# A router in split rows, and the routing of the last group placed between pieces of its product

**Profile.** The page is one execution under the profiler, slowest core; times in us unless marked ns, Lnnn a source line. Parts: engine busy times, 40 slices in busy tenths (PEclk is TensorE's granted clock), DMA queues, the critical chain, the costliest instruction groups (busy, mean ns, idle before and its releaser), DMA issues.

```text
span 2220.2 us, 38717 instructions
## 1 busy us (share of the span) xinstructions
PE 2070.8 (93%) x12300; PEld 1795.2 (81%) x12301; DVE 1382.7 (62%) x2341; ACT 954.4 (43%) x1446; POOL 601.1 (27%) x600
## 2 busy tenths in 40 slices
PE   8989999999999649999999999999999999999990
PEld 4656778788878539899899999998998999989980
DVE  4342266776687757665666666676666666666644
ACT  3231022122122225554555555555555555555534
POOL 3000012443443521321232232323222322223214
PEclk9999999999999869999999999999999999999995
DMA  7795233434342357867787787888777878878826
GB/s 277 258 270 172 84 119 135 138 118 150 122 142 91 134 168 249 253 204 231 211 258 232 223 245 243 232 261 249 234 239 210 256 228 244 263 226 246 241 69 208
DMA packets 149488, 451.38 MB, mean 203 GB/s; under 512 B 43488, under 2 KB 45536, under 8 KB 145248
## 3 DMA queue, kind: packets, MB, share of 16 engines
q1 hardware_dynamic: 98592, 277.59, 39.2%
q0 software_dynamic: 50848, 173.14, 26.9%
HBM read 337.50 MB, written 117.78 MB: 205 GB/s over the span
## 4 chain that ended last, share of the span: by engine, by line
PE 87%; DVE 4%; issue 3%; DMA 2%; ACT 2%; DVEq 1%; ACTq 0%; POOL 0%; POOLq 0%; SPq 0%
PE ps L980 34%; PE ps L840 16%; PE ps L1008 15%; PE ps L783 4%; PE ps L968 3%; PE ps L825 3%; PE ps L1016 3%; PE ps L881 2%; PE ps L798 2%; PE ps L749 1%; PE ps L868 1%; DMA xch<-x 1%; PE ps L973 1%; ACT L1225 1%; DVE fin_r L1731 1%
## 5 line engine op out<-in xcount | busy, mean ns | idle before, releaser
L1008 PE MATMUL ps<-wd_hi,hidT 128*128 128x512 f32 x1056 | 293.0, 402 | 0.4 <-ACT hidT L1231 0.4
L1513 DVE TENSOR_TENSOR wd_lo<-wraw,wd_hi 128x1024 fp32r<-128x1024 f32 x132 | 161.6, 1225 | 156.7 <-ACT wd_hi L1184 153.0
L1008 PEld LDWEIGHTS ps<-wd_hi,hidT 128*128 128x128 f32 x1056 | 190.0, 188 | 36.3 <-ACT hidT L1231 0.8
L1513 DVE TENSOR_TENSOR wu_lo<-wraw,wu_hi 128x1024 fp32r<-128x1024 f32 x132 | 160.7, 1219 | 52.6 <-ACT wu_hi L1184 48.9
L980 PE MATMUL ps<-mxT_hi,wg_hi 128*128 128x256 f32 (+2 forms) x1056 | 163.5, 298 | 30.2 <-issue 26.9
L980 PEld LDWEIGHTS ps<-mxT_hi,wg_hi 128*128 128x128 f32 x1056 | 145.5, 192 | 43.9 <-issue 31.5
L1134 ACT CAST xt_hi<-ps 128x256 fp32r<-128x256 f32 x128 | 41.4, 375 | 323.1 <-PE ps L825 323.1
L1513 DVE TENSOR_TENSOR wg_lo<-wraw,wg_hi 128x1024 fp32r<-128x1024 f32 x132 | 161.1, 1222 | 29.4 <-ACT wg_hi L1184 29.3
L1872 POOL DMA_INDIRECT sums<-yrow_a,ent_now x33 | 58.3, 1768 | 421.6 <-DVE yrow_a L1589 364.9
L980 PE MATMUL ps<-mxT_lo,wg_hi 128*128 128x256 f32 (+2 forms) x1056 | 158.9, 293 | 0.0
L980 PE MATMUL ps<-mxT_hi,wu_lo 128*128 128x256 f32 (+2 forms) x1056 | 157.2, 291 | 0.0
(11 more groups left out here) (267 smaller groups left out, 4121.3 us busy)
## 6 DMA issues: line engine op xcount, KB each, us to landing
wraw<-expert_w_gate SPq DMA_DIRECT2D x132, 512.0 KB, 5.4
wraw<-expert_w_up SPq DMA_DIRECT2D x132, 512.0 KB, 5.8
wraw<-expert_w_down SPq DMA_DIRECT2D x132, 512.0 KB, 4.3
xch<-x SPq DMA_DIRECT2D x16, 1024.0 KB, 8.8
first_stage<-ych SPq DMA_DIRECT2D x16, 1024.0 KB, 8.9
yt<-first_stage SPq DMA_DIRECT2D x16, 1024.0 KB, 4.9
w_out_s<-fourier_w_out SPq DMA_DIRECT2D x4, 1024.0 KB, 9.2
w_in_s<-fourier_w_in SPq DMA_DIRECT2D x1, 4096.0 KB, 21.7
```

Source lines behind the costliest of these rows:

```text
L1008: mm = nc.tensor.matmul(psY[h], hidT[:, l, c, t * P:(t + 1) * P], wd[r][:, c, cols], start=(i == c == 0), stop=(i == 2 and c == FC - 1))
L1513: nc.vector.tensor_tensor(piece(1, j), wraw[:, j % SLOTS, :], piece(0, j).bitcast(F32), ALU.subtract).then_inc(wlo_ok, 1)
```

**Timings so far.**

| what | value |
|---|---|
| time, median of 3 runs | 2222.4 us (2217.44 to 2226.54) |
| time of the profiled execution | 2222.27 us |
| its span in the profile | 2220.2 us |
| TensorE (PE) busy | 2070.8 us, 93% of the span |
| VectorE (DVE) busy | 1382.7 us, 62% |
| ScalarE (ACT) busy | 954.4 us, 43% |
| from 289 to 672 us (groups 1 to 12 about): PE, DVE, ACT busy | 383.0, 275.9, 90.9 us of 383 |
| the same stretch: granted clock of TensorE | 1.00 |
| from 737 to 770 us (the last group): PE busy, granted clock | 23.8 us of 33, 0.77 |
| waits of TensorE for the router's operands, 290 to 705 us | 2.0 us in 12 times |

**Computes.**

```python
def fourier_mixer(x, w_in, w_out):
    u = (x @ w_in).reshape(B, S, N_FOURIER_GROUPS, FOURIER_GROUP_DIM)   # S = 4096, 4 groups of 256
    f = jnp.fft.fft2(u.astype(jnp.float32), axes=(1, 3), norm='ortho').real
    return f.reshape(B, S, D_MODEL).astype(x.dtype) @ w_out             # D_MODEL = 1024

def grouped_moe(h, w_router, b_router, w_gate, w_up, w_down):
    scores = jax.nn.sigmoid((xt @ w_router).astype(jnp.float32))        # 4096 x 32
    sel = (scores + b_router.astype(jnp.float32)).reshape(T, N_GROUPS, EXPERTS_PER_GROUP)
    group_score = lax.top_k(sel, TOP_K)[0].sum(-1)
    group = jnp.argmax(group_score, axis=-1)
    in_group = jnp.take_along_axis(sel, group[:, None, None], axis=1)[:, 0]
    _, local = lax.top_k(in_group, TOP_K)                               # TOP_K = 2
    ...
    # every token goes to its two experts: silu(x @ w_gate) * (x @ w_up) @ w_down, weighted by its gates

def reference(...):
    y = fourier_mixer(x, fourier_w_in[j], fourier_w_out[j])
    x = layer_norm(DEEPNORM_ALPHA * x + y, ln_g[i, 0], ln_b[i, 0])
    y = grouped_moe(x, router_w, router_b, expert_w_gate[i], expert_w_up[i], expert_w_down[i])
    x = layer_norm(DEEPNORM_ALPHA * x + y, ln_g[i, 1], ln_b[i, 1])
```

**Change tried.** The router's operands become split in the same way as those of the products. The turned rows are kept as a high part (hT[0], written by ScalarE as before, now rounded) and a low part (hT[1], a subtraction on VectorE, turn_lo, in front of rows_cross). The router's weights are split once, at the start, and lie side by side (rw2, 2 x 32 columns), so that a matmul of either part of the rows gives 64 rows of partial results in psL; turn_scores adds the two halves while it turns them, with a matmul against two stacked identities (halves), and the sigmoid follows it. The router of group g - 2 now stands between the two halves of the cross product of group g. A turn waits for the low part where it waited for the high part of the bank's last user. The second stage's operands yt and m2s have one buffer in place of two (their room goes to the low parts), and each is loaded once the second stage of the group before is done. In the last group the product into psP is cut into passes, with the router, the turning of scores and the ranks between them. ScalarE copies psL to scT ahead of the turn, and the scores have two buffers in turn (sc2).

The diff, cut to its core:

```diff
--- before.py
+++ after.py
...
-        hT_t = at("hT", 176, 2 * D)
+        hT_t = [at("hT_hi", 176, 2 * D, F32R), at("hT_lo", 152, 2 * D, F32R)]
         lng, lnb = at("lng", 184, D), at("lnb", 188, D)
 
...
@@ -505,6 +509,14 @@
         def last_bank(jj):
             return psX[1 + jj % 2]
 
+        def hT_src(g, jj):
+
+            last = isinstance(g, int) and g >= GROUPS - 2
+            return (last_bank if last else turn_bank)(jj).rearrange("p (c n) -> p c n", c=4)
+
+        def hT_dst(part, jj):
+            return hT[part][:, 4 * (jj // 2):4 * (jj // 2) + 4, jj % 2, :]
+
         def s2_src(jj):
 
...
@@ -626,13 +638,13 @@
                 sp.wait_ge(y1_out[b], 16 * STEPS + 16)
 
             def load_yt(g, b):
-                sp.dma_start(yt[:, b], yd_v[:, ds(2 * g, 2), :]).then_inc(yt_in[b], 16)
+                sp.dma_start(yt, yd_v[:, ds(2 * g, 2), :]).then_inc(yt_in[b], 16)
 
             def load_m2(g, b):
-                sp.dma_start(m2t[:, b], m2[:, ds(2 * g, 2), :]).then_inc(yt_in[b], 16)
+                sp.dma_start(m2t, m2[:, ds(2 * g, 2), :]).then_inc(yt_in[b], 16)
 
             def load_group(g, b):
-                sp.wait_ge(xj_ps, s2_base(g - 2) + 4)
+                sp.wait_ge(xj_ps, s2_base(g - 1) + 4)
                 load_yt(g, b)
                 load_m2(g, b)
 
@@ -642,11 +654,10 @@
             load_yt(0, 0)
             load_m2(0, 0)
             sp.wait_ge(ab_ps, AB_JOBS)
-            load_yt(1, 1)
-            load_m2(1, 1)
             sp.dma_start(lng[:, :], bcast(ln_g[0], P)).then_inc(ln_in, 16)
             sp.dma_start(lnb[:, :], bcast(ln_b[0], P)).then_inc(ln_in, 16)
             sp.dma_start(rwv, router_w.rearrange("(c p) e -> p c e", p=P)).then_inc(rb_in, 16)
+            load_group(1, 1)
             for b in range(2):
                 load_group(2 + b, b)
             with sp.Fori(1, GROUPS // 2 - 1) as i:
...
-                        pe.wait_ge(xj_ev, base_j - 1 + jj)
+                        pe.wait_ge(th_lo, 4 * g - 9 + jj)
                     elif jj == 3:
                         pe.wait_ge(xj_ev, base_j + 1)
...
-                                                  yt[:, b, q, cc * P:(cc + 1) * P],
-                                                  m2t[:, b, q, :], start=True, stop=True)
+                                                  yt[:, q, cc * P:(cc + 1) * P],
+                                                  m2t[:, q, :], start=True, stop=True)
                     mm.then_inc(xj_ps, 1)
 
-            def product_half(ps, m, w, h, edge_row=False):
+            def product_half(ps, m, w, h, edge_row=False, passes=range(3)):
                 cols = slice(h * HALF, (h + 1) * HALF)
...
@@ -835,18 +846,13 @@
                         for c in range(CH):
                             nc.tensor.matmul(ps[:, cols], edge[l][:, c, :], A[r][:, c, cols],
                                              start=(n == 0 and c == 0), stop=False)
-                for n, (l, r) in enumerate(PASSES):
+                for n in passes:
+                    l, r = PASSES[n]
                     for c in range(CH):
                         mm = nc.tensor.matmul(ps[:, cols], xt[l][:, m, c, :], w[r][:, c, cols],
                                               start=(n == 0 and c == 0 and not edge_row),
                                               stop=(n == 2 and c == CH - 1))
                 return mm
-
-            def product(g, m, ps, w, free, done, edge_row=False):
-                if not is_first(g):
-                    pe.wait_ge(free, g)
-                product_half(ps, m, w, 0, edge_row)
-                product_half(ps, m, w, 1, edge_row).then_inc(done, 1)
 
             def turn_rows(g, b, base_j):
                 last = isinstance(g, int) and g >= GROUPS - 2
...
                         elif jj < 3:
                             pe.wait_ge(xj_ev, base_j - 2 + jj)
                             pe.wait_ge(xl_ev, 4 * g + 10 + jj)
                         else:
-                            pe.wait_ge(xj_ev, base_j + 1)
+                            pe.wait_ge(th_lo, 4 * g + 1)
                         dst = (last_bank if last else turn_bank)(jj)
                         for c in range(4):
...
@@ -869,24 +875,22 @@
                                                      rows[:, b, s, cc * P:(cc + 1) * P], ident)
                         mm.then_inc(xj_ps, 1)
 
-            def router(g, base_j, dst=psL):
-
-                if is_first(g):
-                    pe.wait_ge(rb_in, 32)
-                elif dst is psL:
-                    pe.wait_ge(rk_ev, g - 1 if isinstance(g, int) and g == GROUPS - 1 else g)
+            def router(g, dst=psL):
+
                 for c in range(CH):
                     if c % 4 == 0:
-                        pe.wait_ge(xj_ev, base_j + 2 + c // 2)
-                    mm = nc.tensor.matmul(dst, rwv[:, c, :], hT[:, c, :, :].rearrange("p s n -> p (s n)"),
-                                          start=(c == 0), stop=(c == CH - 1))
+                        pe.wait_ge(th_lo, 4 * g + 2 + c // 2)
+                    for r in range(2):
+                        mm = nc.tensor.matmul(dst, rw2[:, c, :, :].rearrange("p r e -> p (r e)"),
+                                              hT[r][:, c, :, :].rearrange("p s n -> p (s n)"),
+                                              start=(c == r == 0), stop=(r == 1 and c == CH - 1))
                 mm.then_inc(lg_ps, 1)
 
             def turn_scores(g, dst=psS):
                 own_wait(pe, sg_ok, g + 1, pe_gate)
                 for s in range(2):
-                    mm = nc.tensor.transpose(dst[:, s * E:(s + 1) * E], scT[:, s * P:(s + 1) * P],
-                                             ident[0:E, 0:E])
+                    mm = nc.tensor.matmul(dst[:, s * E:(s + 1) * E], scT[:, s * P:(s + 1) * P],
+                                          halves[0:2 * E, :], start=True, stop=True)
                 mm.then_inc(st_ps, 1)
 
...
+            def cross_product(g):
+                if not is_first(g):
+                    pe.wait_ge(q_ev, g)
+                product_half(psQ, 1, B, 0, is_first(g))
+                if not is_first(g, 2):
+                    router(g - 2)
+                product_half(psQ, 1, B, 1, is_first(g)).then_inc(q_ps, 1)
+
             def group(g, i, b):
                 pe.wait_ge(xj_ev, s2_base(g) + 4)
                 pe.wait_ge(xl_ev, 4 * g + 4)
                 if is_first(g):
                     pe.wait_ge(edge_ok, 2)
-                product(g, 1, psQ, B, q_ev, q_ps, edge_row=is_first(g))
+                cross_product(g)
                 if not is_first(g, 2):
                     turn_scores(g - 2)
-                product(g, 0, psP, A, p_ev, p_ps)
+                if not is_first(g):
+                    pe.wait_ge(p_ev, g)
+                product_half(psP, 0, A, 0)
+                product_half(psP, 0, A, 1).then_inc(p_ps, 1)
                 if not (isinstance(g, int) and g == GROUPS - 1):
                     second_stage(g + 1, i if b == 0 else i + 1, 1 - b)
                 if not is_first(g, 2):
                     ranks(g - 2)
                 if not is_first(g):
                     turn_rows(g - 1, 1 - b, tr_base(g))
-                    router(g - 1, tr_base(g))
 
             second_stage(0, 0, 0)
             group(0, 0, 0)
             group(1, 0, 1)
+            pe.wait_ge(rw_lo, 1)
             with pe.Fori(1, GROUPS // 2 - 1) as i:
                 for b in range(2):
                     group(2 * i + b, i, b)
@@ -926,18 +941,21 @@
             group(g - 1, GROUPS // 2 - 1, 0)
             pe.wait_ge(xj_ev, s2_base(g) + 4)
             pe.wait_ge(xl_ev, 4 * g + 4)
-            product(g, 1, psQ, B, q_ev, q_ps)
+            cross_product(g)
             turn_scores(g - 2)
             turn_rows(g - 1, 0, tr_base(g))
-            router(g - 1, tr_base(g), psL2)
+            pe.wait_ge(p_ev, g)
+            product_half(psP, 0, A, 0, passes=range(1))
+            router(g - 1, psL2)
+            product_half(psP, 0, A, 0, passes=range(1, 2))
+            turn_scores(g - 1, psS2)
+            product_half(psP, 0, A, 0, passes=range(2, 3))
+            product_half(psP, 0, A, 1, passes=range(1))
             ranks(g - 2)
-            pe.wait_ge(p_ev, g)
-            product_half(psP, 0, A, 0)
-            turn_scores(g - 1, psS2)
-            product_half(psP, 0, A, 1).then_inc(p_ps, 1)
+            product_half(psP, 0, A, 1, passes=range(1, 3)).then_inc(p_ps, 1)
             ranks(g - 1, psR2)
             turn_rows(g, 1, tr_base(GROUPS))
-            router(g, tr_base(GROUPS))
+            router(g)
             turn_scores(g)
             ranks(g)
...
                     if jj == 0 and not is_first(g):
                         act.wait_ge(lg_ps, g)
-                    hh = jj // 2
-                    last = isinstance(g, int) and g >= GROUPS - 2
-                    src = (last_bank if last else turn_bank)(jj)
```

(87 more changed lines are left out.)

**Predicted.** The prediction took TensorE as the limit between 289 and 705 us, with VectorE's release becoming the last wait. Fourteen rounds at 5.5 us (77 us) plus 3 us in the last group led to 2300 us, range 2262 to 2316.

**Effect.** The kernel now needs 3.5% more time.

The changed kernel takes 2298.85 us (median of 4 runs, 2292.25 to 2307.87), the kernel before 2222.99 us (median of 4, 2217.44 to 2226.54): a ratio of 1.0346, with a 95% interval of 1.0304 to 1.0389. It is slower by 75.9 us.

The account below looks back on a forecast made before the run.

Parts of the forecast that it names:

- VectorE's release becomes the last wait, a gap of about 3.8 us: In each round, four subtractions of 0.65 us ahead of rows_cross delay freeing psQ; new gap before the cross product about 3.8 us.
- The gap lowers the clock, at 2.8 us a time: Behind the gap, the cross product's matmuls start slowly on a lowered clock: 2.8 us more each round.
- The router falls from 3.6 to 1.9 us: The 3.64 us router becomes 16 matmuls of 256 columns inside the cross product, about 1.9 us: 1.7 us saved.
- A round grows by 5.5 us, fourteen of them by 77: Each round grows by about 2.7 us from the late release and 2.8 us from the clock; fourteen rounds make 77 us.
- The last group: 3 us more: In the last group the product starts earlier, but VectorE's longer order around choose and place gives that back; 3 us put on it.

**Why the prediction was right.**

The prediction gave 2300 us, with a range of 2262 to 2316; measured were 2298.85 us. The main cause is the one it named. The four low-part subtractions stand on VectorE in front of rows_cross, which empties psQ, so TensorE waits 3.75 us for the next cross product and then starts it on a lowered clock: a round grew from 32.48 to 37.60 us. With only rows_cross moved ahead of them, to right behind choose, and all else of the change kept, a round took 31.75 us and the kernel 2221.06 us, beside 2225.09 for the kernel before. So the rounds' loss, 66.4 of the 70 us between the profiled executions, hangs on the order of one engine's list. The 7.2 us at the end do not: there the kernel with rows_cross ahead was 10.1 us slower than the kernel before.

Point by point:

- *VectorE's release becomes the last wait, a gap of about 3.8 us.* Right: TensorE idles 3.75 us in front of the cross products from group 2 on (3.81 in the first of the fourteen), ended by rows_cross. The low parts took 0.69 us each, where 0.65 was estimated. Not named was a second, small wait: the last turn writes the bank that the first low part reads, and waits 0.60 us for it. The sum holds it all the same, for the prediction lets the turn end near 647.5 us where the trace before has 646.95, without saying why.
- *The gap lowers the clock, at 2.8 us a time.* Right in kind, too dear in size. In the round looked at, the first sixteen matmuls behind the gap took 5.81 us (665.63 to 671.44) at a granted clock of 0.62, where the kernel with rows_cross ahead takes 3.75 (633.13 to 636.88): 2.06 us more. Over all fourteen it is 1.95 us in the mean, since in four of them the sixteen took only 5.3 us. The price of 2.8 us came from a single gap, in group 1 of the kernel before, behind which they took 6.41 us; the granted clock of 0.74 that is given with it is that of 257 to 270 us, and over the sixteen matmuls alone it was 0.55. With 28 matmuls put into each gap the clock stayed at 1.00 and the kernel took 2268.21 us, 30.6 us less, so 2.2 us for each gap. This is what the Trainium skill describes under "TensorE: Matmul & The Clock Gate", section "HAM oscillation — how this bites in real kernels": a loop whose wait is long enough in every step lets the clock fall in every step, and pays the way back each time. The trace agrees: all fourteen of these cross products started slowly, with 3.06 to 3.75 us for the first eight matmuls, where the kernel with rows_cross ahead needs 2.09.
- *The router falls from 3.6 to 1.9 us.* Right: 3.57 to 1.82 us. The eight matmuls of 256 columns in plain float32 (the profile lists each as two instructions) took 0.446 us each, the sixteen in split rows 0.114, a factor of 3.9. The Trainium skill, "FP8 and Floating Point Precision", section "TensorE Precision Notes", has true float32 as four passes through the array, and this factor agrees. But 1.75 us a round is the whole gain of the change, and the rest of it cost almost four times that.
- *A round grows by 5.5 us, fourteen of them by 77.* A little too dear. The thirteen rounds between the cross products of groups 2 and 15 grew by 5.12 us each (37.60 for 32.48), 66.4 us. The terms are 3.75 for the gap, 0.60 for the turn, 1.95 for the clock, 1.75 off for the router, and 0.32 that were not foreseen: turning the scores is now a matmul over 64 rows and takes 0.56 us where the transpose took 0.24. They sum to 4.87; the other 0.25 is not assigned. The fourteenth cross product, group 15's, is itself 3.9 us longer (15.0 us and not 11.1, with the router inside it and a slow start), and from group 0's cross product to group 2's it is 0.5 us more. Together the trace has 70.8 us for the 77.
- *The last group: 3 us more, since VectorE's longer order gives back what the product gains by starting earlier.* Right in size and in kind, as far as the trace tells. Behind the last cross product 3.25 us were lost. TensorE is through with the last product earlier than before, 20.5 us behind the cross product's end where it was 24.7, at about 813.8 us. But VectorE first waits 5.37 us for ranks that stand behind four pieces of that product on TensorE, then places tokens and chooses, and takes the product only at 819.16 us, 25.8 us behind the cross product's end where it was 24.7. The other 2.1 us come later and are not assigned:

```profile
...
810.13 0.23 DVE L1471 TENSOR_TENSOR rank<-ps,base 128x72 f32<-128x72 f32 x1 [5.37 <-PE ps L904]
...
819.16 2.34 DVE L1413 TENSOR_TENSOR rows<-rows,ps 128x1024 f32<-128x1024 f32 x2
...
```

That last reading is of the trace alone; no run changed the last group's order by itself. That 2300 us lies within 1.2 us of the median is in part luck. The forecast's own terms add up to 80 us, or 2302 us; the trace has 74.0 us from group 0 on, with a slow start that is cheaper than forecast and a turning of the scores that is dearer; and the four runs of the changed kernel lie between 2292 and 2308 us.

**What to carry to other kernels.**

When work is taken off the limiting engine and put on another, look at what stands behind it in that engine's list: here 2.7 us of cheap subtractions, on an engine that idles 7.3 us elsewhere in the round, sat in front of the step that frees an accumulator. Releases go first, as soon as their data is there: with the release first, a round took 31.75 us and not 37.60. And price a gap on TensorE as the idle time plus the slow start behind it: here 3.75 us of waiting cost about 2 us more.

**What the runs showed that was not expected.**

A gap need not be as long as 3.75 us to lower the clock, and its length alone does not decide. With only the first of the four subtractions left in front of rows_cross the kernel took 2259.06 us. TensorE then idles 1.69 us in front of each cross product (after the 0.60 us wait for the last turn), and the clock fell in six of the fourteen rounds. In two rounds with the same work and the same gap the granted clock was 0.86 and 1.00 over 12 us:

```profile
...
563.00:575.00 12.00, 9.71 (x46) 7.79 (x46) 11.29 (x21) 3.64 (x7) 5.58 (x9) 0.86 0.56 186
599.00:611.00 12.00, 9.69 (x57) 8.14 (x56) 11.41 (x19) 4.12 (x8) 6.33 (x9) 1.00 0.55 183
...
```

With rows_cross ahead of all four subtractions, where only the wait of 0.60 us is left in the round, the granted clock was 1.00 from 315 us to 698 us. What decides between the rounds with the gap of 1.69 us was not tried.
